# Moving the 8x8 inversion of a DeltaNet chunk from GpSimd to VectorE, with its set-up, a weight split and some filler matmuls re-ordered

## The chip, the cores and the metric

The kernel runs on one core of a Trainium2 chip. The metric is device time in microseconds of one execution. Engines: PE is TensorE (PEld its weight loads), DVE is VectorE, ACT is ScalarE, POOL is GpSimd, and SP is the queue from which nearly all DMAs are issued. Each engine runs its own instruction stream in order; streams meet only at semaphores.

## The reference

A two-layer backbone over 256 context tokens and 256 latent tokens, width 1024, in float32. Layer 0 mixes tokens by a gated linear recurrence and by a bidirectional gated DeltaNet with 8 heads, layer 1 by attention; each is followed by a squared-ReLU MLP. Each layer is modulated by vectors `c @ w_mod + b_mod`. The change lies in the DeltaNet and beside it. Its core, for each head and chunk of tokens, is the solution of a unit lower triangular system:

```python
decay = jnp.exp(jnp.where(causal, gcum[..., :, None] - gcum[..., None, :], -jnp.inf))
m = jnp.where(strict, jnp.einsum('nbhid,nbhjd->nbhij', k_beta, kc) * decay, 0.0)
rhs = jnp.concatenate([vc * bc[..., None], k_beta * jnp.exp(gcum)[..., None]], axis=-1)
sol = lax.linalg.triangular_solve(eye + m, rhs, left_side=True, lower=True, unit_diagonal=True)
...
def step(S, xs):
    v_new = u_i - jnp.einsum('bhck,bhkv->bhcv', w_i, S)
    o = jnp.einsum('bhck,bhkv->bhcv', q_i, S) + jnp.einsum('bhij,bhjv->bhiv', attn_i, v_new)
    S = S * jnp.exp(gl)[..., None, None] + jnp.einsum('bhck,bhcv->bhkv', k_i, v_new)
    return S, o
```

The kernel takes chunks of 128 tokens, so it inverts 128x128 triangular matrices.

## The kernel before

**Large products.** Each weight unit (4 blocks of 128x256 numbers) is loaded by SP into one of four `raw` slots, split by ACT (`split_hi`) and DVE (`split_lo`) into a high and a low part of a reduced float32, and multiplied on PE in three passes. `split_done` counts the splits; SP waits for it before it loads a slot again.

**DeltaNet.** After the input projections come eight steps q = 0 to 7, each for two heads and two chunks, both directions: four 128x128 matrices `d_n` (minus the strict triangle). They are inverted from small blocks to large. First every 8x8 block on the diagonal is inverted: `neighbours` on DVE picks the entries of these blocks (a masked product L2225, a reduction L2227, a product L2229), a matmul (L2994) spreads them over the partitions, ACT copies them to `near` (L1341, L1342), and `spread` on POOL does the forward substitution in two copies and 14 small operations, each waiting for the last by a semaphore (L817 to L823), and writes the block-diagonal inverse `d_t` by two large products (L830, `g_ti`). Then four levels (8, 16, 32, 64) double the block: a first product on PE (L3077), a mask on DVE (`masked`, L2212), a second product (L3086), an addition on DVE (`reduced`, L2296), a gathered copy on ACT (`gathered`, L1384), a transposition (L3104, for the last level L3108), and its copy on ACT (`flipped`, L1367, L1371). Two halves c = 0, 1 of the four matrices take turns.

**A step is a software pipeline.** While step q is inverted, step q+1 is prepared (`decay`, `k_k` L2951, `system` L2218, `neighbours`, `spread`, row sums L2976 and their exponential `d_qd` L1361, `betas` L1325), and step q-1 uses its inverse for the recurrence over the state (`k_state` L3019, L3032, `out_state` L3044, L3056, L3067; `rest_of_v` L2257, `values` L2269, `state` L2285 on DVE). Every engine's order within the step is written out by hand, as a list of calls. In odd steps the recurrence starts afresh, and `k_state` and `out_state` of its first half are left out. POOL also makes masked gates for step q+2 (`log_gates`, L803).

**Fillers.** The 24 units of modulation weights that PE multiplies during these steps are called `mod_filler` (L2599, numbers 16 to 39 of the kernel). `FILLERS` says how many go behind which point of a step; a step that it does not name has two at point 4. SP loads them in order; the fourth of a group of eight (k = 3) reuses the slot of unit "out"+1:

```python
if layer == 0 and k in (0, 2, 3):
    sp.wait_ge(split_done, SEG["out"]["unit"] + (0, 0, 1, 2)[k] + PRIME_SPLIT)
sp.wait_ge(mod_used, it * KT + (KT * first + k + 1))
...
j = (k + 2) % RAW
```

PE multiplies these units in their order as well, and waits for each one's DMA.

**Ahead of the steps,** the last bodies of the input projection run with L2 normalizations beside them (`beside(b, w)`, w = 0 to 3); there `neighbours(0)` and then `spread(0)` prepare step 0.

Of the kernel before, what the change touches and what calls it, by code (L numbers as in the profile page):

```python
# [17 lines left out]
ALU = mybir.AluOpType  # L18
ENG = mybir.EngineType

P = 128
# [129 lines left out]
BY_PE = 5 * MOD_BATCH  # L151
FILLERS = {0: {3: 2, 4: 2, 5: 2, 6: 2}, 7: {2: 2, 4: 2}}
LATE = 56
# [30 lines left out]
def build(nc, a, out):  # L184

    ctx = ExitStack()
    with ctx:
# [530 lines left out]
        def _(pool):  # L718
# [93 lines left out]
            def spread(q):  # L812

                pool.wait_ge(a_near, 2 * q + 2)
                if q:
                    pool.wait_ge(g_ti, 2 * q)
                pool.tensor_copy(t_rows[:, 1], place_of.unsqueeze(1).to_broadcast([P, 4, LOCAL]))  # L817
                glink(pool.tensor_copy(t_rows[:, 0], place_of[:, ::-1].unsqueeze(1).to_broadcast([P, 4, LOCAL])))
                t_ = t_rows.rearrange("p d i c -> p (d i) c")
                x_ = near[:, :, :, :].rearrange("p d i (c k) -> p (d i) c k", k=LOCAL)  # L820
                for k in range(LOCAL - 1, 0, -1):
                    glink(pool.tensor_tensor(t_add[:, :, 0:k], x_[:, :, 0:k, k], t_[:, :, k:k + 1].to_broadcast([P, 8, k]), ALU.mult))
                    glink(pool.tensor_tensor(t_[:, :, 0:k], t_[:, :, 0:k], t_add[:, :, 0:k], ALU.add))  # L823
                if q >= 2:
                    for c in range(2):
                        pool.wait_ge(p_x[c], turns(q - 2, LAST, c))
                m_ = C("local").rearrange("p (b c) -> p b c", c=LOCAL).unsqueeze(1).to_broadcast([P, 4, P // LOCAL, LOCAL])
                for d in range(2):
                    x_ = t_rows[:, d] if d else t_rows[:, d, :, ::-1]
                    pool.tensor_tensor(d_t[q % 2][:, d].rearrange("p i (b c) -> p i b c", c=LOCAL),  # L830
                                       x_.unsqueeze(2).to_broadcast([P, 4, P // LOCAL, LOCAL]), m_, ALU.mult).then_inc(g_ti, 1)
# [57 lines left out]
            for q in range(STEPS):  # L889
                tail, prep = q >= 1, q + 1 < STEPS  # L890
                if tail:
                    masked_scores(q - 1)
                if prep:
                    decayed_betas(q + 1)
                decayed_q(q)
                if tail:
                    decayed_values(q - 1, 0)
                if q >= 3:
                    gated(q - 3)
                if not prep:  # L900
                    pool.wait_ge(v_sc, STEPS)
                    lru_half(0)
                    lru_half(1)
                if prep:
                    spread(q + 1)
                if tail:
                    decayed_values(q - 1, 1)
                if q + 2 < STEPS:
                    log_gates(q + 2, 1)
                    log_gates(q + 2, 0)  # L910
# [13 lines left out]
        def _(act):  # L924
# [352 lines left out]
            def beside(b, w):  # L1277
# [32 lines left out]
                if b == LRU_TILES + 1 and w == 0:  # L1310
                    betas(0)
                    decay(0)
                if b == LRU_TILES + 1 and w == 2:
                    neighbours(0)
# [20 lines left out]
            def neighbours(q):  # L1335

                act.wait_ge(p_near, q + 1)
                if q:
                    act.wait_ge(g_ti, 2 * q)
                x_ = bank[R0 if q else R2][:, 0:4 * LOCAL * LOCAL].rearrange("p (i e) -> p i e", i=4)  # L1340
                act.activation(near[:, 1], x_, ACT.Copy).then_inc(a_near, 1)  # L1341
                act.activation(near[:, 0], x_[:, :, ::-1], ACT.Copy).then_inc(a_near, 1)  # L1342
# [85 lines left out]
            flipped(0, -1, 1)  # L1428
            split_hi(SEG["out"]["unit"] + 1, 1)
            betas(1)  # L1430
            for q in range(STEPS):
# [14 lines left out]
                if q >= 2:  # L1446
                    squares(q - 2)
                flipped(q, 1, 0)
                gathered(q, 1, 1)
                if prep:  # L1450
                    neighbours(q + 1)
                flipped(q, 1, 1)
                gathered(q, 2, 0)
# [8 lines left out]
                flipped(q, 2, 1)  # L1462
                if prep:
                    rows(q + 1, 0)
                if q + 2 < STEPS:
                    betas(q + 2)
                if prep:
                    gathered(q + 1, -1, 0)
                    gathered(q + 1, -1, 1)
# [248 lines left out]
        def _(dve):  # L1718
# [449 lines left out]
            def beside(b, w):  # L2168
# [33 lines left out]
                if b == LRU_TILES + 1 and w == 1:  # L2202
                    system(0)
                    for part in range(3):
                        neighbours(0, part)

# [13 lines left out]

            def neighbours(q, part):

                if part == 0:
                    dve.wait_ge(v_n, q + 1)
                    link(dve.tensor_tensor(d_b[:, :, :], d_n[q % 2][:, :, :], C("local").unsqueeze(1).to_broadcast([P, 4, P]), ALU.mult))  # L2225
                if part == 1:
                    link(dve.tensor_reduce(n_rows, d_b[:, :, :].rearrange("p i (b c) -> p i c b", c=LOCAL), mybir.AxisListType.X, ALU.add))  # L2227
                if part == 2:
                    dve.tensor_tensor(flat(d_b[:, 0:2]).rearrange("p (i r c) -> p i r c", i=4, r=LOCAL),  # L2229
                                      n_rows.unsqueeze(2).to_broadcast([P, 4, LOCAL, LOCAL]),  # L2230
                                      place_of.unsqueeze(1).unsqueeze(3).to_broadcast([P, 4, LOCAL, LOCAL]), ALU.mult).then_inc(v_near, 1)

# [81 lines left out]
            for q in range(STEPS):  # L2314
# [4 lines left out]
                masked(q, 0, 1)  # L2319
                if q == 0:  # L2320
                    split_lo(SEG["out"]["unit"] + 1, 1)
                if tail:
# [5 lines left out]
                if tail:  # L2328
                    values(q - 1, 0)
                reduced(q, 1, 0)  # L2330
                masked(q, 1, 1)
                if prep:
                    neighbours(q + 1, 0)
                scores(q)
                masked(q, 2, 0)
                reduced(q, 1, 1)
                if prep:
                    neighbours(q + 1, 1)
                    neighbours(q + 1, 2)
                if flip_turn(q):  # L2340
# [5 lines left out]
                if tail:  # L2346
                    rest_of_v(q - 1, 1)
                masked(q, 3, 0)
                reduced(q, 2, 1)
                if tail:  # L2350
                    values(q - 1, 1)
# [232 lines left out]
        def _(pe):  # L2584
# [405 lines left out]
            def neighbours(q):  # L2990
                pe.wait_ge(v_near, q + 1)
                if q:
# [171 lines left out]
            for q in range(STEPS):  # L3164
# [34 lines left out]
                if tail:  # L3199
                    out_values(t, 0)  # L3200
                    state(t, 0)
                if prep:
                    neighbours(q + 1)
                mod_filler(mods_in(q, 3))

                second_product(q, 2, 0)
                flip(q, 1, 1)
                if tail:
                    k_state(t, 1)
                    out_state(t, 1)  # L3210
# [217 lines left out]
```

## Time and profile before

| | us |
|---|---|
| median of 3 runs | 1359.39 |
| the three runs | 1357.22, 1359.39, 1359.93 |
| the profiled execution | 1357.22 |
| its span, first to last instruction | 1355.4 |
| PE busy in the span | 1314.2 (97%) |
| DVE busy | 856.0 (63%) |
| ACT busy | 696.4 (51%) |
| POOL busy | 285.6 (21%) |

The mean granted clock of PE is 0.992 of full speed. The eight steps begin at 347.75 us of the span and their last matmuls are followed by the output projection at about 562 us. A row of the timeline gives the start, the time busy, the engine, the line of the kernel and the operation, what it writes and reads, how many instructions were merged, and in brackets how long the engine stood idle before it and what ended that. Times of matmuls overlap by about 0.15 us, as they are pipelined.

### The profile page before, as it was taken

What the parts mean: (1) busy time and instruction counts of PE and PEld (TensorE: products, weight loads), DVE (VectorE), ACT (ScalarE), POOL (GpSimd) and SP (SyncE); (2) the same over time, 40 slices, a digit from 0 to 9 for tenths busy, and PEclk for the clock granted to TensorE, in tenths of its full rate; (3) what the DMA queues carried; (4) which work ended last, traced back from release to release, by engine and by line L of the source; (5) the groups of instructions that cost most, each with busy time, mean ns of one, the idle gap of its engine ahead of it and who ended that gap; (6) DMA issues with size and microseconds to landing.
All of it is one profiled execution on the core that took longest, in us unless ns stands there. A gap on an engine that the chain in (4) does not pass through costs nothing.

```text
span 1355.4 us, 27299 instructions
## 1 busy us (share of the span) xinstructions
PE 1314.2 (97%) x10946; PEld 1232.7 (91%) x10946; DVE 856.0 (63%) x1285; ACT 696.4 (51%) x1123; POOL 285.6 (21%) x368
## 2 busy tenths in 40 slices
PE   6999999999799999999999999999999999999998
PEld 4899999988578888999999999999999988999998
DVE  4754789995346756543577666566746666876663
ACT  4458888878455455422534322333226655664553
POOL 2000223310577887711100000000030000200002
PEclk8999999999899999999999999999999999999999
DMA  9722323232230111123366566555424320557662
GB/s 326 202 79 82 91 80 92 79 86 71 61 126 32 32 59 37 63 79 110 132 202 192 183 191 196 186 187 186 140 92 127 94 63 30 186 161 228 187 198 86
DMA packets 138029, 170.67 MB, mean 126 GB/s; under 512 B 10912, under 2 KB 121760, under 8 KB 137920
## 3 DMA queue, kind: packets, MB, share of 16 engines
q1 hardware_dynamic: 137312, 168.94, 39.8%
q8 instruction: 79, 1.29, 0.4%
q0 software_dynamic: 608, 0.19, 0.1%
q14 instruction: 30, 0.25, 0.1%
HBM read 168.06 MB, written 1.05 MB: 125 GB/s over the span
## 4 chain that ended last, share of the span: by engine, by line
PE 77%; DVE 10%; ACT 6%; issue 3%; POOL 2%; DMA 1%; SPq 0%; ACTq 0%; DVEq 0%; POOLq 0%
PE bank L2673 54%; PE bank L2681 4%; DVE w_lo L1730 3%; PE bank L3077 2%; PE bank L3086 2%; DVE qkv L1816 2%; ACT w_hi L929 1%; PE bank L2599 1%; POOL qkv L786 1%; PE bank L3032 1%; PE bank L3104 1%; PE bank L3343 1%; PE bank L3366 1%; DMA first_w<-in_w_mod 1%; PE bank L2951 1%
## 5 line engine op out<-in xcount | busy, mean ns | idle before, releaser
L1730 DVE TENSOR_TENSOR w_lo<-raw,w_hi 128x1024 fp32r<-128x1024 f32 x212 | 264.3, 1248 | 297.7 <-ACT w_hi L929 297.5
L929 ACT ACTIVATE w_hi<-raw 128x1024 fp32r<-128x1024 f32 x212 | 223.5, 1055 | 375.3 <-PE bank L2673 371.6
L2673 PE MATMUL bank<-h_hi,w_hi 128*128 128x256 f32 x1472 | 300.5, 282 | 5.6 <-DVE w_lo L1730 3.2
L2673 PE MATMUL bank<-h_hi,w_lo 128*128 128x256 f32 x1472 | 294.1, 278 | 0.0
L2673 PE MATMUL bank<-h_lo,w_hi 128*128 128x256 f32 x1472 | 288.7, 279 | 0.0
L2673 PEld LDWEIGHTS bank<-h_hi,w_hi 128*128 128x128 f32 x1472 | 226.0, 188 | 15.2 <-issue 10.5
L2673 PEld LDWEIGHTS bank<-h_hi,w_lo 128*128 128x128 f32 x1472 | 225.5, 188 | 0.0
L2673 PEld LDWEIGHTS bank<-h_lo,w_hi 128*128 128x128 f32 x1472 | 222.9, 189 | 0.4 <-DVE h_lo L2055 0.2
L2673 PE MATMUL bank<-hid_hi,w_hi 128*128 128x256 f32 x768 | 171.9, 278 | 0.0
L2673 PE MATMUL bank<-hid_lo,w_hi 128*128 128x256 f32 x768 | 170.8, 277 | 0.0
L2673 PE MATMUL bank<-hid_hi,w_lo 128*128 128x256 f32 x768 | 170.7, 277 | 0.0
L754 POOL TENSOR_TENSOR n_sq<-xT 128x512 f32<-128x512 f32 (+1 forms) x18 | 17.1, 952 | 569.3 <-DVE xT L1845 568.6
L2673 PEld LDWEIGHTS bank<-hid_hi,w_hi 128*128 128x128 f32 x768 | 125.3, 188 | 1.6 <-issue 1.6
L2673 PEld LDWEIGHTS bank<-hid_lo,w_hi 128*128 128x128 f32 x768 | 125.5, 188 | 0.0
L2673 PEld LDWEIGHTS bank<-hid_hi,w_lo 128*128 128x128 f32 x768 | 125.2, 188 | 0.0
L1873 DVE SCALAR_TENSOR_TENSOR late_sum<-late_w,cs,late_sum 128x1024 f32<-128x1024 f32 x70 | 87.7, 1278 | 0.0
L1367 ACT ACTIVATE d_tt<-bank 128x256 f32<-128x256 f32 x64 | 23.8, 383 | 53.5 <-PE bank L3104 53.4
L2673 PE MATMUL bank<-mix_hi,w_hi 128*128 128x256 f32 x256 | 50.7, 280 | 0.0
L1816 DVE SCALAR_TENSOR_TENSOR qkv<-bank,vec,qkv 128x510 f32<-128x510 f32 (+1 forms) x72 | 48.2, 737 | 3.4 <-ACT qkv L995 3.4
L2673 PE MATMUL bank<-mix_hi,w_lo 128*128 128x256 f32 x256 | 50.1, 277 | 0.0
L1027 ACT ACTIVATE hid_hi<-relu 128x512 f32 (+2 forms) x64 | 31.1, 518 | 36.2 <-DVE relu L1786 36.2
L786 POOL TENSOR_TENSOR qkv<-qkv,sigm 128x512 f32<-128x512 f32 x18 | 35.3, 1995 | 65.6 <-ACT sigm L1021 65.6
(376 smaller groups left out, 2488.6 us busy)
## 6 DMA issues: line engine op xcount, KB each, us to landing
raw<-in_mlp_w SPq DMA_DIRECT2D x128, 512.0 KB, 3.7
late_w<-in_w_mod SPq DMA_DIRECT2D x56, 512.0 KB, 4.4
raw<-in_even_w_in SPq DMA_DIRECT2D x48, 512.0 KB, 3.7
raw<-in_w_mod SPq DMA_DIRECT2D x24, 512.0 KB, 4.4
first_w<-in_w_mod SPq DMA_DIRECT2D x16, 512.0 KB, 11.1
raw<-in_even_w_out SPq DMA_DIRECT2D x16, 512.0 KB, 3.5
raw<-in_attn_w_qkv SPq DMA_DIRECT2D x16, 512.0 KB, 3.5
raw<-in_attn_w_o SPq DMA_DIRECT2D x8, 512.0 KB, 3.4
```

The costliest lines, as they stand in the source:

```text
L754: glink(pool.tensor_tensor(sq_[:, min(k, 1), 0:n], x_, x_, ALU.mult))
L786: pool.tensor_tensor(qkv[:, i], qkv[:, i], sigm[:, i % 2], ALU.mult).then_inc(s_silu, 1)
L929: act.activation(stored(w_hi, j, four), raw[:, j % RAW], ACT.Copy).then_inc(hi_ready, 1)
L1027: act.activation(bass_tok(hid_hi, it * 4 + (2 * pair + t), n0), relu[:, 2 * pair + t, 0:T - n0], ACT.Copy).then_inc(s_hid, 1)
L1367: act.activation(flat(d_tt[q % 2][:, 2 * c:2 * c + 2]), bank[TP[c]][:, 0:256], ACT.Copy).then_inc(a_tt[c], 1)
L1730: dve.tensor_tensor(stored(w_lo, j, four), raw[:, j % RAW], stored(w_hi, j, four).bitcast(F32), ALU.subtract).then_inc(split_done, 1)
L1816: ins = dve.scalar_tensor_tensor(out=y[:, :, o0:o0 + w_], in0=x_[:, :, i0:i0 + w_], scalar=vec[:, bass.ds(tl + (VEC[cn] + j * nt_), 1)], i ...
L1873: ins = dve.scalar_tensor_tensor(out=acc[:, :], in0=late_w[:, x % RAW], scalar=cs[:, k, v:v + 1], in1=acc[:, :], op0=ALU.mult, op1=ALU.add)
L2673: return pe.matmul(bank[2 * pair + t][:, c - n0:c - n0 + CTX], w_[:, k, t * P:(t + 1) * P], x_[:, c:c + CTX], start=(kk == 0 and first and ...
L2681: return pe.matmul(bank[2 * (j // s["upp"]) + t][:, 0:n], stored(w, j, True)[:, k, t * P:(t + 1) * P], h[:, kk, 0:n], start=(kk == 0 and f ...
L3077: mm = pe.matmul(out_, d_n[q % 2][:, 2 * c + i], slot_cols(q, 2 * c + i, LEVELS[l]), start=True, stop=True)
L3086: mm = pe.matmul(out_, d_tt[q % 2][:, 2 * c + i], d_pc[:, c, :, i], start=True, stop=True)
```

## The change

The forward substitution moves from POOL's `spread` to a new DVE function `local`, in two parts (two copies and k = 7 to 5; then k = 4 to 1). The semaphore `v_near` now counts twice a step, for `neighbours` and for `local`. DVE's `neighbours(q+1)`, three parts at two places until now, is called as one ahead of `reduced(q, 1, 0)`; on PE and ACT it comes behind `flip`/`flipped(q, 1, 1)`. On ACT, `betas(q+2)` comes ahead of `rows(q+1, 0)`. On POOL, `log_gates(q+2, 1)` comes ahead of `spread(q+1)`. The split of unit "out"+1 moves within the code of step 0: on ACT from ahead of the steps to the place ahead of `flipped(0, 1, 0)`, on DVE from behind `masked(0, 0, 1)` to behind `masked(0, 1, 1)`. The eight fillers of step 0, two at each of the points 3 to 6 until now, stand at the points 0 to 5. In the set-up, ACT's `neighbours(0)` goes from w = 2 to w = 3, and DVE's `local(0)` is called at w = 3.

```diff
@@ -149,7 +149,7 @@
...
 BY_PE = 5 * MOD_BATCH
-FILLERS = {0: {3: 2, 4: 2, 5: 2, 6: 2}, 7: {2: 2, 4: 2}}
+FILLERS = {0: {0: 1, 1: 2, 2: 1, 3: 2, 4: 1, 5: 1}, 7: {2: 2, 4: 2}}
 LATE = 56
@@ -811,16 +811,7 @@
...
-                pool.wait_ge(a_near, 2 * q + 2)
-                if q:
-                    pool.wait_ge(g_ti, 2 * q)
-                pool.tensor_copy(t_rows[:, 1], place_of.unsqueeze(1).to_broadcast([P, 4, LOCAL]))
-                glink(pool.tensor_copy(t_rows[:, 0], place_of[:, ::-1].unsqueeze(1).to_broadcast([P, 4, LOCAL])))
-                t_ = t_rows.rearrange("p d i c -> p (d i) c")
-                x_ = near[:, :, :, :].rearrange("p d i (c k) -> p (d i) c k", k=LOCAL)
-                for k in range(LOCAL - 1, 0, -1):
-                    glink(pool.tensor_tensor(t_add[:, :, 0:k], x_[:, :, 0:k, k], t_[:, :, k:k + 1].to_broadcast([P, 8, k]), ALU.mult))
-                    glink(pool.tensor_tensor(t_[:, :, 0:k], t_[:, :, 0:k], t_add[:, :, 0:k], ALU.add))
+                pool.wait_ge(v_near, 2 * q + 2)
                 if q >= 2:
@@ -901,12 +892,13 @@
...
                     lru_half(1)
+                if q + 2 < STEPS:
+                    log_gates(q + 2, 1)
                 if prep:
...
                 if q + 2 < STEPS:
-                    log_gates(q + 2, 1)
                     log_gates(q + 2, 0)
@@ -1310,7 +1302,7 @@
...
                     decay(0)
-                if b == LRU_TILES + 1 and w == 2:
+                if b == LRU_TILES + 1 and w == 3:
                     neighbours(0)
@@ -1336,7 +1328,7 @@
...
                 if q:
-                    act.wait_ge(g_ti, 2 * q)
+                    act.wait_ge(v_near, 2 * q)
                 x_ = bank[R0 if q else R2][:, 0:4 * LOCAL * LOCAL].rearrange("p (i e) -> p i e", i=4)
@@ -1426,7 +1418,6 @@
...
             flipped(0, -1, 1)
-            split_hi(SEG["out"]["unit"] + 1, 1)
             betas(1)
@@ -1445,11 +1436,13 @@
...
                     squares(q - 2)
+                if q == 0:
+                    split_hi(SEG["out"]["unit"] + 1, 1)
                 flipped(q, 1, 0)
                 gathered(q, 1, 1)
+                flipped(q, 1, 1)
                 if prep:
                     neighbours(q + 1)
-                flipped(q, 1, 1)
                 gathered(q, 2, 0)
@@ -1460,11 +1453,10 @@
...
                 flipped(q, 2, 1)
-                if prep:
-                    rows(q + 1, 0)
                 if q + 2 < STEPS:
...
                 if prep:
+                    rows(q + 1, 0)
                     gathered(q + 1, -1, 0)
@@ -2201,8 +2193,9 @@
...
                     system(0)
-                    for part in range(3):
-                        neighbours(0, part)
+                    neighbours(0)
+                if b == LRU_TILES + 1 and w == 3:
+                    local(0)
@@ -2218,17 +2211,32 @@
...
-            def neighbours(q, part):
-
-                if part == 0:
-                    dve.wait_ge(v_n, q + 1)
-                    link(dve.tensor_tensor(d_b[:, :, :], d_n[q % 2][:, :, :], C("local").unsqueeze(1).to_broadcast([P, 4, P]), ALU.mult))
-                if part == 1:
-                    link(dve.tensor_reduce(n_rows, d_b[:, :, :].rearrange("p i (b c) -> p i c b", c=LOCAL), mybir.AxisListType.X, ALU.add))
-                if part == 2:
-                    dve.tensor_tensor(flat(d_b[:, 0:2]).rearrange("p (i r c) -> p i r c", i=4, r=LOCAL),
-                                      n_rows.unsqueeze(2).to_broadcast([P, 4, LOCAL, LOCAL]),
-                                      place_of.unsqueeze(1).unsqueeze(3).to_broadcast([P, 4, LOCAL, LOCAL]), ALU.mult).then_inc(v_near, 1)
+            def neighbours(q):
+
+                dve.wait_ge(v_n, q + 1)
+                link(dve.tensor_tensor(d_b[:, :, :], d_n[q % 2][:, :, :], C("local").unsqueeze(1).to_broadcast([P, 4, P]), ALU.mult))
+                link(dve.tensor_reduce(n_rows, d_b[:, :, :].rearrange("p i (b c) -> p i c b", c=LOCAL), mybir.AxisListType.X, ALU.add))
+                dve.tensor_tensor(flat(d_b[:, 0:2]).rearrange("p (i r c) -> p i r c", i=4, r=LOCAL),
+                                  n_rows.unsqueeze(2).to_broadcast([P, 4, LOCAL, LOCAL]),
+                                  place_of.unsqueeze(1).unsqueeze(3).to_broadcast([P, 4, LOCAL, LOCAL]), ALU.mult).then_inc(v_near, 1)
+
+            def local(q, k1=LOCAL - 1, k0=0):
+
+                if k1 == LOCAL - 1:
+                    dve.wait_ge(a_near, 2 * q + 2)
+                    if q:
+                        dve.wait_ge(g_ti, 2 * q)
+                    link(dve.tensor_copy(t_rows[:, 1], place_of.unsqueeze(1).to_broadcast([P, 4, LOCAL])))
+                    link(dve.tensor_copy(t_rows[:, 0], place_of[:, ::-1].unsqueeze(1).to_broadcast([P, 4, LOCAL])))
+                t_ = t_rows.rearrange("p d i c -> p (d i) c")
+                x_ = near[:, :, :, :].rearrange("p d i (c k) -> p (d i) c k", k=LOCAL)
+                for k in range(k1, k0, -1):
+                    link(dve.tensor_tensor(t_add[:, :, 0:k], x_[:, :, 0:k, k], t_[:, :, k:k + 1].to_broadcast([P, 8, k]), ALU.mult))
+                    ins = dve.tensor_tensor(t_[:, :, 0:k], t_[:, :, 0:k], t_add[:, :, 0:k], ALU.add)
+                    if k > 1:
+                        link(ins)
+                if k0 == 0:
+                    ins.then_inc(v_near, 1)
@@ -2317,8 +2325,6 @@
...
                 masked(q, 0, 1)
-                if q == 0:
-                    split_lo(SEG["out"]["unit"] + 1, 1)
                 if tail:
@@ -2327,16 +2333,15 @@
...
                     values(q - 1, 0)
+                if prep:
+                    neighbours(q + 1)
                 reduced(q, 1, 0)
                 masked(q, 1, 1)
-                if prep:
-                    neighbours(q + 1, 0)
+                if q == 0:
+                    split_lo(SEG["out"]["unit"] + 1, 1)
                 scores(q)
...
                 reduced(q, 1, 1)
-                if prep:
-                    neighbours(q + 1, 1)
-                    neighbours(q + 1, 2)
                 if flip_turn(q):
@@ -2345,8 +2350,12 @@
...
                     rest_of_v(q - 1, 1)
+                if prep:
+                    local(q + 1, LOCAL - 1, 4)
                 masked(q, 3, 0)
                 reduced(q, 2, 1)
+                if prep:
+                    local(q + 1, 4, 0)
                 if tail:
@@ -2988,7 +2997,7 @@
...
             def neighbours(q):
-                pe.wait_ge(v_near, q + 1)
+                pe.wait_ge(v_near, 2 * q + 1)
                 if q:
@@ -3199,12 +3208,12 @@
...
                     state(t, 0)
+                mod_filler(mods_in(q, 3))
+
+                second_product(q, 2, 0)
+                flip(q, 1, 1)
                 if prep:
                     neighbours(q + 1)
-                mod_filler(mods_in(q, 3))
-
-                second_product(q, 2, 0)
-                flip(q, 1, 1)
                 if tail:
```

## Rows read from the trace of the kernel before

**Rows 1.** Stretches: length, busy (x count) of PE, PEld, DVE, ACT, POOL; clock, DMA

```profile
403.80:431.30 27.50, 26.41 (x223) 23.94 (x222) 17.28 (x41) 13.98 (x34) 19.84 (x33) 1.00 0.12 40
...
365.00:371.40 6.40, 5.76 (x32) 3.40 (x36) 1.39 (x4) 0.87 (x3) 3.00 (x12) 0.50 0.36 95
```

**Rows 2.** Who waited for whom, TensorE, 345 to 540 us: total, times, longest

```profile
PE bank L2994 <- DVE d_b L2229: 5.3, 7, 2.8
...
PE bank L2599 <- DMA raw<-in_w_mod: 1.5, 2, 0.9
```

**Rows 3.** TensorE in order of time, set-up and step 0

```profile
347.75 1.00 PE L3077 MATMUL bank<-d_t,d_n 128*128 128x128 f32 x4 [3.12 <-POOL d_t L830]
...
355.52 0.41 PE L3104 MATMUL bank<-cst,d_tc 128*128 128x128 f32 x2 [2.34 <-ACT d_tc L1384]
...
361.57 0.61 PE L3077 MATMUL bank<-d_t,d_n 128*128 128x128 f32 x4
...
368.65 1.23 PE L3086 MATMUL bank<-d_pc,d_tt 128*128 128x128 f32 x4
...
380.21 0.61 PE L3077 MATMUL bank<-d_t,d_n 128*128 128x128 f32 x4
```

**Rows 4.** TensorE in order of time, steps 1 and 2

```profile
390.18 0.61 PE L3077 MATMUL bank<-d_t,d_n 128*128 128x128 f32 x4
...
403.29 0.66 PE L3005 MATMUL bank<-cst,qkv 128*128 128x128 f32 x4 [0.69 <-ACT d_qd L1361]
...
403.78 0.61 PE L3077 MATMUL bank<-d_t,d_n 128*128 128x128 f32 x4
...
406.39 0.66 PE L3104 MATMUL bank<-cst,d_tc 128*128 128x128 f32 x4 [0.22 <-ACT d_tf L1371]
...
417.16 0.61 PE L3077 MATMUL bank<-d_t,d_n 128*128 128x128 f32 x4
```

**Rows 5.** VectorE in order of time, steps 0 to 2

```profile
360.44 0.41 DVE L2296 TENSOR_TENSOR d_t<-d_t,bank 128x256 f32<-128x256 f32 x1
...
388.98 0.41 DVE L2296 TENSOR_TENSOR d_t<-d_t,bank 128x256 f32<-128x256 f32 x1
...
399.70 0.42 DVE L2296 TENSOR_TENSOR d_t<-d_t,bank 128x256 f32<-128x256 f32 x1 [0.24 <-PE bank L3086]
...
415.07 0.41 DVE L2296 TENSOR_TENSOR d_t<-d_t,bank 128x256 f32<-128x256 f32 x1
```

**Rows 6.** VectorE's groups by line and shape: total busy, mean ns of one

```profile
L2225 DVE TENSOR_TENSOR d_b<-d_n,cst 128x512 f32<-128x512 f32 x8 | 10.1, 1262 | 0.0
...
L2227 DVE TENSOR_REDUCE vec<-d_b 128x32 f32<-128x512 f32 x8 | 8.7, 1082 | 0.0
...
L2229 DVE TENSOR_TENSOR d_b<-vec 128x256 f32<-128x256 f32 x8 | 4.1, 517 | 0.3
...
L2148 DVE TENSOR_TENSOR xc<-l_b,gy 128x512 f32<-128x512 f32 x8 | 5.5, 692 | 0.3
...
L2305 DVE SCALAR_TENSOR_TENSOR qkv<-qkv,vec 128x256 f32<-128x256 f32 x12 | 11.1, 960 | 0.0
...
L2076 DVE SCALAR_TENSOR_TENSOR sp_p<-sp_p,sp_b 128x64 f32<-128x64 f32 x7 | 1.6, 225 | 0.2
```

**Rows 7.** ScalarE in order of time, set-up and step 1

```profile
341.97 1.28 ACT L1148 ACT_TABLE_LOAD   x1
...
403.13 1.64 ACT L1325 ACTIVATE d_b<-cst,beta,sp_x 128x128 f32<-128x128 f32 x4
```

**Rows 8.** GpSimd in order of time, set-up and step 2

```profile
345.15 2.46 POOL L830 TENSOR_TENSOR d_t<-vec,cst 128x512 f32<-128x512 f32 x2
...
429.48 1.04 POOL L803 TENSOR_TENSOR d_gu<-cst,g_hi 128x512 fp32r<-128x512 f32 x1
```

**Rows 9.** The page's costliest groups: the split of a weight unit on VectorE

```profile
L1730 DVE TENSOR_TENSOR w_lo<-raw,w_hi 128x1024 fp32r<-128x1024 f32 x212 | 264.3, 1248 | 297.7 <-ACT w_hi L929 297.5
```

**Rows 10.** DMA issues, 353 to 362 us: count, KB, us to landing

```profile
raw<-in_w_mod SPq DMA_DIRECT2D x1, 512.0 KB, 3.4
```

More of the change, by code:

```diff
@@ L3201, in _ @@
                     state(t, 0)
-                if prep:
-                    neighbours(q + 1)
                 mod_filler(mods_in(q, 3))
@@ L3207, in _ @@
                 flip(q, 1, 1)
+                if prep:
+                    neighbours(q + 1)
                 if tail:
```

## The prediction

> **What bounds the kernel now.** I read the granted clock and the waits of TensorE first, then the eight DeltaNet steps in order of time on each engine, since the edits lie in these steps and the set-up ahead of them. In a middle step TensorE is busy for 26.41 of 27.50 us at full clock, VectorE for 17.28 and GpSimd for 19.84 [rows 1]. So a step is TensorE's time plus a few holes in it: something moved off TensorE's path gains at most a hole, and something put on it costs all of its length. The holes that the change can close are the wait of L2994 for the last part of `neighbours`, 5.3 us in seven steps, 2.8 of it in step 0 [rows 2]; a wait of 1.5 us for modulation weights [rows 2]; and 2.34 us at the start of step 0 [rows 3]. In steps 1 to 6 the first hole is 5.3 - 2.8 = 2.5 us in all. The others of a step are 0.69 and 0.22 us behind ScalarE [rows 4].
>
> **Part 1: the set-up.** `neighbours(0)` of ScalarE goes behind the last two L2 roots, so its copies end where the table load now begins, 341.97 [rows 7]. The local inversion (two copies, fourteen small linked operations) moves from GpSimd to VectorE. The nearest VectorE operations with a link take 0.225 us at 64 columns [rows 6]; sixteen are at most 3.6 us. From about 342.3 that is 345.9, where GpSimd now starts to spread at 345.15 [rows 8]. TensorE waits for this spread already (3.12 us [rows 3]), so the lateness counts: +0.8 us, 0.3 to 1.2.
>
> **Part 2: step 0.** One modulation unit slips into the 2.34 us hole, at no cost, and two more take what `betas(1)` gains by no longer standing behind `split_hi`. But the split of unit "out"+1 moves behind `neighbours(1)`, and the load of the fourth modulation unit waits for that split, since it reuses the slot (`load_mod`, k = 3). The new fillers ask for this unit after `k_q(0)`, ahead of L3077 at 361.57 [rows 3]. When can it be there? `reduced(0,1,0)`, now at 360.44 [rows 5], comes behind the three operations of `neighbours`, 1.262 + 1.082 + 0.517 = 2.86 us [rows 6], so it ends at 363.7; a masked product and ScalarE's copy add about 0.5; the two halves of the split at most 1.25 each [rows 9]; issue 0.2 and landing 3.4 us [rows 10]: 370.3. TensorE stands for nearly 9 us. It then starts at half clock, as it did from 365.0 to 371.4 behind the 2.8 us wait, at 0.50 [rows 1, 2]. At that pace the filler (0.9), the first product, transposition and second product (2.2) and two more fillers (1.9) bring it to 375.4 for the product that now starts at 368.65 [rows 3]: +6.7. From there to the end of the step four units fewer are left (2.0 us), no wait for weights (1.5), and less at half clock (1.3), and L2994 comes in (0.55): +2.5 at that place. The step ends as the later ones do (part 4), but with 0.9 more, as its fillers hid ScalarE's wait until now: +3.5. Step 0: +6.0 us. If the unit landed in time only some 1 us would be left; a longer spell at half clock gives +8.
>
> **Part 3: `neighbours` as one block ahead of `reduced(q,1,0)`.** In-order VectorE makes `reduced`, and behind it `gathered` and the first product of level 2, late by 2.86 us [rows 6]. Now `reduced` starts at 388.98 in step 1 and takes 0.41; TensorE comes for it at 390.18: 0.79 us spare. In step 2 it starts at 415.07 and is wanted at 417.16: 1.68 spare [rows 4, 5]. Odd steps lack `out_state` in front of it and even ones have it, so three steps lose 2.07 and three 1.18: 9.7 us, less the 2.5 of waits that end: +7.2. Without any collision with GpSimd the first operation would take 0.692 like L2148 of the same shape [rows 6] and the block 2.29: six steps lose 0.57 less each, +3.8; with another collision each, +10. I take +7.2, as the means were measured beside the same GpSimd work.
>
> **Part 4: the end of a step.** Two things come late here.
> ScalarE now does `betas(q+2)` (1.64 us [rows 7]) before the row exponential for which TensorE already waits 0.69 us at L3005 [rows 4]. Some 0.3 us of the betas lie beside the row sums, the rest is new: 1.3 us, less the 0.22 at L3104 [rows 4] that vanishes as `d_tf` is no longer late: +1.1 a step in steps 1 to 5.
> The other is `spread`. The second half of the local inversion starts behind `reduced(q,2,1)`, at 400.1 in step 1's time [rows 5], and needs eight operations of at most 0.225: 1.7 us. At that moment GpSimd, released by the same row sums, starts the two operations of `log_gates(q+2,1)`, 1.04 us each [rows 8]. Where VectorE reads two tensors of SBUF while GpSimd works, it is held up: L2305 takes 0.960 us on average, twice what 256 columns from PSUM take (0.41 and 0.42 for L2296 [rows 5]), and L2225 takes 1.262 against 0.692 [rows 6]. If both GpSimd operations get between the eight, the inversion ends at 403.9; two spreads in 2.46 us [rows 8] make 406.4. L3077 wants the result at 403.78 [rows 4]: +2.6, less 0.22, +2.4. This covers ScalarE's lateness, they are not added. So +2.4 in five steps, 12.0 us; with no such hold-up 5 x 1.1 = 5.5. Step 6 has neither `betas` nor `log_gates`: 401.8 + 2.46 is 0.5 past 403.78: +0.5. Part: +12.5, 6 to 15. I take the upper, as the held-up rows are the like of it: SBUF operands, same neighbour.
> The Trainium skill (SBUF — State Buffer, "SBUF: two separate sides") says that a VectorE operation with two SBUF inputs and a GpSimd operation exclude each other for a whole instruction. By that rule part 4 is +12.5, without it +6; L2225's 1.262 against 0.692 agrees with the rule.
>
> The 5 us of small operations that leave GpSimd gain nothing: TensorE waits for it in no step but the set-up. The rest of the inversion on VectorE (two copies, six operations, 1.8 us) lies in an idle stretch ahead of `masked(q,3,0)`, and would cost only what exceeds it.
>
> **Sum.** 0.8 + 6.0 + 7.2 + 12.5 = +26.5 us. The profiled execution took 1357.22 us (span 1355.4), which is also the fastest of three; the median is 2.2 above. 1357.2 + 26.5 = 1383.7 us.
>
> **Rivals.**
> - No alternation with GpSimd: part 4 is +6.0, the sum +20.0, 1377.2 us. For it: the small operations have gaps and GpSimd's may be served differently. Against it: rows of L2305 and L2225. Chance 0.2.
> - The unit's load is hidden after all, as the SP queue or the split runs ahead: step 0 costs 1, 1378.7 us. Against it: the wait on `split_done` and the order of VectorE are in the code. Chance 0.08.
> - The new holes bring the half clock into later steps too. It came behind waits of 3.12 and 2.8 us [rows 2, 3], not behind 2.34. If it came once in each of steps 1 to 5, each with a spell like that of 6.4 us [rows 1], half of it lost, 16 us more: about 1400 us. The new holes of 2.1 and 2.6 us lie near this border. Chance 0.12.
> - Faster: the block of `neighbours` is over before TensorE comes. The place is `reduced(q,1,0)`; it decides from a block of 0.79 us down in odd steps and 1.68 in even ones. Then only the closed holes count, 5.3 + 1.5 + 1.5 for the fillers: 1348.9 us. Against it: even uncontended, the reduction alone takes 1.082 [rows 6]. Chance 0.06; no change by such gains against such losses, 0.04.
>
> **How the numbers follow.** The forecast itself has 0.5, with its own range 1375 to 1392 (parts 3 and 4 at their bounds in opposite directions). The range 1369 to 1398 takes in the first two rivals at the low end of their other terms and part of the third; outside are the two cases at or under the present time (0.1) and the clock in all steps (about 0.08). A measurement here tells 0.2% (2.7 us) from no change: faster 0.06, same 0.04, slower 0.9.
>
> **What would show it.** Part 1: the wait of the first L3077 for L830 grows from 3.12 to about 4. Part 2: L2599 waits once for 8 to 9 us in step 0, right behind `k_q(0)`, and the clock is 0.5 behind it. Part 3: L2994 has no wait; L3077 waits for L2296 or ScalarE for its gathered copy, 2.1 and 1.2 us in turn. Part 4: L3005 waits 1.9 to 2.0 us for `d_qd`, L3077 then about 1.3 for `d_t` of GpSimd; the small VectorE operations show some of a microsecond among others of 0.2. The forecast is wrong if the block or the filler's wait is absent, or if the clock falls in later steps.

## The result and the profile after

The changed kernel took 1393.41 us (median of three runs, 1392.30 to 1395.88), the kernel before 1359.39: a ratio of 1.0257, 95% interval 1.023 to 1.0286. It is slower by 34 us. The profiled executions took 1393.43 and 1357.22 us; their spans, 1391.3 and 1355.4, differ by 35.9 us. The readings below divide these 35.9 us up.

On the page of the changed kernel TensorE's busy time rose from 1314.2 to 1324.6 us, by 10.4, although it has the same 10946 matmuls, and GpSimd has 128 instructions fewer, which VectorE has more:

```profile
span 1391.3 us, 27306 instructions
...
PE 1324.6 (95%) x10946; PEld 1242.3 (89%) x10946; DVE 888.4 (64%) x1413; ACT 697.5 (50%) x1123; POOL 254.1 (18%) x240
```

The waits of TensorE in the steps, 345 to 590 us (total, times, longest), answer to [rows 2]:

```profile
PE bank L3014 <- ACT d_qd L1353: 12.7, 7, 2.0
PE bank L3086 <- POOL d_t L821: 10.4, 8, 3.9
PE bank L3086 <- DVE d_t L2304: 9.7, 6, 2.1
PE bank L2608 <- DMA raw<-in_w_mod: 8.8, 1, 8.8
```

The wait of L2994 (now L3003) is gone, the hole of 2.34 us at L3104 has shrunk to 0.41, and the six waits of 0.23 us for `d_tf` are gone. Four others have come or grown: at L3014 for ScalarE's row exponential (4.1 us before), at L3086 for GpSimd's spread (3.1 before, all of it in the set-up), at L3086 for `reduced` of VectorE (none before), and one of 8.8 us at a filler (1.5 before). These four are 41.6 us against 8.7, 32.9 more; the holes that closed, 5.3, 1.9 and 1.4 us, make it 24.3. Another 1.0 us lies ahead of the steps. The remaining 10.6 us stand in no wait. They match the 10.4 us by which the busy time of the same matmuls rose, and what made them slower is the clock. These are TensorE's rows for 345 to 600 us (length, busy time, granted clock), before and then after:

```profile
345.00:600.00 255.00, 236.01 (x1954) 0.98 0.18 60
```

```profile
345.00:600.00 255.00, 211.44 (x1651) 0.93 0.16 52
```

A clock of 0.93 over 255 us, where only the levels 1.2 and 2.4 GHz (0.5 and 1) occur, is 2 x 0.07 x 255 = 36 us at the lower one; 0.98 is 10 us. (The two rows do not hold the same work, but what the earlier kernel has more of in its row is output projection, and that runs at full clock in both.) In the 26 us more TensorE was idle for a small part and ran at half speed for the rest, which costs it up to half of them. The clocks are rounded to 0.01, so each product is right to within 3 us.

TensorE in order of time, set-up and step 0, against [rows 3]:

```profile
349.54 1.20 PE L3086 MATMUL bank<-d_t,d_n 128*128 128x128 f32 x4 [3.90 <-POOL d_t L821]
...
373.05 1.08 PE L2608 MATMUL bank<-raw,cs 128*32 128x256 f32 x8 [8.82 <-DMA raw<-in_w_mod]
374.06 1.22 PE L3086 MATMUL bank<-d_t,d_n 128*128 128x128 f32 x4
...
378.37 1.13 PE L3095 MATMUL bank<-d_pc,d_tt 128*128 128x128 f32 x4
...
389.24 0.95 PE L3086 MATMUL bank<-d_t,d_n 128*128 128x128 f32 x4 [0.91 <-POOL d_t L821]
```

The first L3086 waits 3.90 instead of 3.12 us, and the matmuls behind it run at half clock for longer than before: TensorE's row for 348.50 to 355.50 us has a clock of 0.51, where the kernel before had 0.57 from 347.50 to 351.50 and full clock behind that. The filler L2608 stands for 8.82 us, and behind it the products take twice as long (1.22 for 0.61). The step's last first product starts at 389.24 instead of 380.21. Steps 1 and 2, against [rows 4]:

```profile
402.65 0.78 PE L3086 MATMUL bank<-d_t,d_n 128*128 128x128 f32 x4 [2.12 <-DVE d_t L2304]
...
418.03 0.66 PE L3014 MATMUL bank<-cst,qkv 128*128 128x128 f32 x4 [2.02 <-ACT d_qd L1353]
419.71 0.72 PE L3086 MATMUL bank<-d_t,d_n 128*128 128x128 f32 x4 [1.02 <-POOL d_t L821]
420.23 1.05 PE L3117 MATMUL bank<-cst,d_t 128*128 128x128 f32 x4
...
435.24 0.71 PE L3086 MATMUL bank<-d_t,d_n 128*128 128x128 f32 x4 [0.72 <-DVE d_t L2304]
```

At 402.65 and 435.24 TensorE waits for `reduced(q,1,0)`, at 418.03 for `d_qd` and at 419.71 for `d_t`. The four transpositions at 420.23 take 1.05 us where they took 0.60: half clock. The stretches at the ends of steps 0 to 5 (TensorE's rows; the second number is its busy time, the third-last its clock), and ahead of them those behind the waits for `reduced` in steps 1 and 3:

```profile
403.00:407.00 4.00, 4.00 (x24) 0.57 0.00 0
465.50:469.50 4.00, 3.87 (x34) 1.00 0.00 0
```

```profile
389.50:393.00 3.50, 3.50 (x19) 0.51 0.00 0
420.00:424.00 4.00, 4.00 (x24) 0.57 0.02 4
450.50:454.50 4.00, 3.04 (x16) 0.57 0.02 4
481.50:485.50 4.00, 3.62 (x19) 0.57 0.00 0
514.00:518.00 4.00, 3.64 (x31) 1.00 0.00 0
543.00:547.00 4.00, 3.62 (x19) 0.57 0.01 4
```

Five of the six ends run at about half clock, that of step 4 at full, behind the same two holes (2.03 and 0.96 us). The wait for `reduced` is 2.12 us in step 1 and in step 3, and only in step 1 does the clock fall behind it. VectorE in step 1, against [rows 5]:

```profile
399.17 0.68 DVE L2217 TENSOR_TENSOR d_b<-d_n,cst 128x512 f32<-128x512 f32 x1
...
401.01 1.26 DVE L2219 TENSOR_TENSOR d_b<-vec 128x256 f32<-128x256 f32 x1
402.19 0.41 DVE L2304 TENSOR_TENSOR d_t<-d_t,bank 128x256 f32<-128x256 f32 x1
...
413.71 0.99 DVE L2234 TENSOR_TENSOR vec<-near,vec 128x32 f32<-128x32 f32 x1
414.75 0.97 DVE L2235 TENSOR_TENSOR vec<-vec 128x32 f32<-128x32 f32 x1
415.75 0.20 DVE L2234 TENSOR_TENSOR vec<-near,vec 128x24 f32<-128x24 f32 x1
```

and GpSimd beside it:

```profile
413.62 1.04 POOL L803 TENSOR_TENSOR d_gu<-cst,g_hi 128x512 fp32r<-128x512 f32 x1 [11.64 <-PE bank L2985]
414.62 1.04 POOL L803 TENSOR_TENSOR d_gl<-cst,g_lo 128x512 fp32r<-128x512 f32 x1
417.10 2.46 POOL L821 TENSOR_TENSOR d_t<-vec,cst 128x512 f32<-128x512 f32 x2 [1.44 <-DVE vec L2235]
```

The block of `neighbours` (399.17 to 402.19) stands ahead of `reduced`. Beside other GpSimd work L2217 takes only 0.68 here, and L2219 takes 1.26. Over all eight calls the block's three operations take 0.88, 1.09 and 0.94 us. In the local inversion the operations at 413.71 and 414.75 take 0.99 and 0.97 us, one for each of the two operations of `log_gates`, and the six behind them about 0.2 each. So `spread` starts at 417.10, and `d_t` is there when the second part of it ends.

### The profile page after: what moved, and what is told of

Same layout as the page of the kernel before. It is cut to its first block, busy times and chain, and to the rows that moved or that the text cites. A ratio compares the mean times of both kernels' runs of the same rounds, so it can differ in the third digit from the quotient of the medians.

```text
span 1391.3 us, 27306 instructions
## 1 busy us (share of the span) xinstructions
PE 1324.6 (95%) x10946; PEld 1242.3 (89%) x10946; DVE 888.4 (64%) x1413; ACT 697.5 (50%) x1123; POOL 254.1 (18%) x240
## 3 DMA queue, kind: packets, MB, share of 16 engines
HBM read 168.06 MB, written 1.05 MB: 122 GB/s over the span
## 4 chain that ended last, share of the span: by engine, by line
PE 75%; DVE 9%; ACT 5%; issue 5%; POOL 4%; DMA 1%; SPq 0%; DVEq 0%; ACTq 0%; POOLq 0%
PE bank L2682 55%; PE bank L2690 4%; DVE w_lo L1722 2%; PE bank L3086 2%; POOL d_t L821 1%; PE bank L3095 1%; DVE qkv L1808 1%; ACT w_hi L921 1%; PE bank L2608 1%; DMA first_w<-in_w_mod 1%; PE bank L3352 1%; PE bank L3375 1%; PE bank L3065 1%; POOL qkv L786 1%; PE bank L2945 1%
## 5 line engine op out<-in xcount | busy, mean ns | idle before, releaser
L3086 PE MATMUL bank<-d_t,d_n 128*128 128x128 f32 x256 | 44.7, 300 | 20.2 <-POOL d_t L821 10.4
L3086 PEld LDWEIGHTS bank<-d_t,d_n 128*128 128x128 f32 x256 | 36.5, 205 | 28.2 <-issue 17.0
```

Of the source, the lines that this page charges most:

```text
L3086: mm = pe.matmul(out_, d_n[q % 2][:, 2 * c + i], slot_cols(q, 2 * c + i, LEVELS[l]), start=True, stop=True)
```

## The experiments

Each kernel is the changed one with edits undone, unless it is said to be the kernel before with parts done. Medians are of the timed and the profiled execution; ratios are to the kernel before, run on the same chip. The kernel before took 1359.4 us beside the changed kernel, 1357.0 and 1357.2 beside the experiments, and 1355.6 beside the last one. So a gain that is given in us against the 1393.4 of the changed kernel is uncertain by some 3 us; the waits are read in the traces and do not hang on it. TensorE's wait for the first modulation weights, at the start of the kernel, also differs between the executions, from 2.3 to 4.7 us, whatever was edited.

**ScalarE's order undone.**

```diff
-                if q + 2 < STEPS:
-                    betas(q + 2)
                 if prep:
                     rows(q + 1, 0)
+                if q + 2 < STEPS:
+                    betas(q + 2)
```

> The changed kernel with one edit undone: on ScalarE the row exponential (d_qd) comes ahead of the betas again. Theory A (the end of a step is set by the later of two chains, and GpSimd's spread is the later one): the wait of TensorE for d_qd falls from 2.03 to 0.69 us in six steps, and the wait for d_t behind it grows from 0.96 to about 2.3, so the sum of both stays near 3.0 and the time stays within 4 us of 1393.4. Theory B (ScalarE's order costs its 1.34 us by itself): six times 1.34, so 8 us less, 1385; with the half clock behind these holes gone too, 1378.

Measured: 1398.47 us (1393.20 to 1400.06), ratio 1.030, interval 1.0275 to 1.0325.

```profile
PE bank L3087 <- POOL d_t L821: 18.3, 8, 3.9
...
PE bank L3015 <- ACT d_qd L1353: 4.8, 7, 0.7
```

What the row exponential gives back, 12.7 to 4.8 us, the wait for GpSimd's `d_t` takes, 10.4 to 18.3. The sum is the same to 0.1 us, and the profiled execution equals that of the changed kernel (1393.20 against 1393.43). The median is 5 us above it, one more than theory A allows, and on the far side of theory B, which is out: undoing ScalarE's order alone gains nothing. TensorE's clock from 345 to 600 us was 0.91, for 0.93; why three of the four executions took 1398 to 1400 us stays open.

**GpSimd's order undone.**

```diff
-                if q + 2 < STEPS:
-                    log_gates(q + 2, 1)
                 if prep:
                     spread(q + 1)
                 if tail:
                     decayed_values(q - 1, 1)
                 if q + 2 < STEPS:
+                    log_gates(q + 2, 1)
                     log_gates(q + 2, 0)
```

> The changed kernel with one edit undone: on GpSimd log_gates(q+2, 1) comes behind spread(q+1) again. Theory A: nothing runs on GpSimd beside the second half of the local inversion, its operations of 1.0 us fall to 0.2, the inverse is there 1.6 to 2 us earlier, and the wait for d_t (0.96 us in steps 0 to 5) is gone, while the 2.03 us for d_qd stay: 6 us less, 1387, and less still if the half clock of these places goes (down to 1378). Theory B (the slow operations of VectorE are not due to GpSimd): they stay at 1.0 us and the time stays at 1393.

Measured: 1383.75 us (1382.75 to 1392.11), ratio 1.0208, interval 1.0169 to 1.0248. The local inversion's operations of 32 and 24 columns on VectorE (total busy, mean ns of one), first in the changed kernel, then here:

```profile
L2235 DVE TENSOR_TENSOR vec<-vec 128x32 f32<-128x32 f32 x8 | 6.4, 800 | 0.3
...
L2234 DVE TENSOR_TENSOR vec<-near,vec 128x24 f32<-128x24 f32 x8 | 4.6, 578 | 0.3
```

```profile
L2233 DVE TENSOR_TENSOR vec<-near,vec 128x24 f32<-128x24 f32 x8 | 1.6, 196 | 0.3
L2234 DVE TENSOR_TENSOR vec<-vec 128x32 f32<-128x32 f32 x8 | 1.6, 194 | 0.3
```

0.800 and 0.578 us fall to 0.194 and 0.196 us. Nothing about them was changed, only what GpSimd does beside them. The waits for GpSimd's `d_t` fall from 10.4 to 4.6 us, and the time by some 10 us (7 by the ratios; one of the four executions was at 1392). In the traces the spans differ by 10.6 us: the wait for `d_t` gives 5.8 and the wait for `reduced` takes 1.5 of them back, TensorE's busy time is 4.0 less, and 2.1 are those first weights. Theory A held.

**Both undone.**

> The changed kernel with both edits undone that the two kernels before it undo singly. Theory A (two chains, the later one counts): the gain is larger than the sum of the two single ones: both waits of a step's end go back to 0.69 and 0.2, 2.1 us in six steps, 13 us, and the six spells at half clock behind them vanish, some 1.5 us each, 9 more: 1370 to 1373. Theory B (each edit has a cost of its own): the gain is the sum of the single gains.

Measured: 1379.22 us (1377.58 to 1387.81), ratio 1.0176, interval 1.0135 to 1.0216. Against 1393.4 that is 14 us, where the single ones gave 10 and, by the profiled executions, 0. The spread of four executions does not tell 14 from 10, but the waits do. The two at a step's end, for `d_qd` and for GpSimd's `d_t`, were 23.1 us in the changed kernel, 23.1 and 17.3 with one order undone, and are 14.4 (4.8 and 9.6) with both: 8.7 less, where the single ones gave 0 and 5.8. So the gain is larger than their sum, as theory A has it, but 6 to 9 us short of its number. TensorE in steps 1 and 2:

```profile
413.23 0.66 PE L3014 MATMUL bank<-cst,qkv 128*128 128x128 f32 x4 [0.69 <-ACT d_qd L1352]
414.69 0.68 PE L3086 MATMUL bank<-d_t,d_n 128*128 128x128 f32 x4 [0.80 <-POOL d_t L821]
...
429.12 0.71 PE L3086 MATMUL bank<-d_t,d_n 128*128 128x128 f32 x4 [1.26 <-DVE d_t L2304]
```

A wait of 0.8 us for `d_t` is left at the end of each step. It comes from the move itself, as the kernels further below with the inversion on GpSimd and the later `neighbours` do not have it (from the end of step 1 on, one wait of 0.24 us). On GpSimd the inversion ran on while VectorE did the rest; on VectorE its second half stands in line behind `masked(q,3,0)` and `reduced(q,2,1)`, which I take for the reason. Here I had counted 0.2.

**VectorE's block undone** (three parts at the old two places).

```diff
-                if prep:
-                    neighbours(q + 1)
                 reduced(q, 1, 0)
                 masked(q, 1, 1)
+                if prep:
+                    neighbours(q + 1, 0)
...
                 reduced(q, 1, 1)
+                if prep:
+                    neighbours(q + 1, 1)
+                    neighbours(q + 1, 2)
```

> The changed kernel with one edit undone: VectorE's neighbours in three parts at its old places, not as a block ahead of reduced(q, 1, 0); TensorE and ScalarE keep the later place. Theory A: TensorE's waits for d_t of VectorE, 9.7 us in steps 1 to 6, are gone, none comes back at L3003, and in step 0 the split and so the filler's unit come 3 us earlier (8.8 to about 6): 13 us less, 1380, or 1377 if half-clock time goes with it. Theory B (the block is needed so that the later chain of near, local inversion and spread is in time): the waits move to L3003 or to the d_t of GpSimd, and the time stays above 1388.

Measured: 1376.15 us (1373.64 to 1377.44), ratio 1.0126, interval 1.0099 to 1.0153.

```profile
PE bank L3021 <- ACT d_qd L1353: 12.7, 7, 2.0
PE bank L3093 <- POOL d_t L821: 9.9, 8, 3.9
PE bank L2615 <- DMA raw<-in_w_mod: 6.5, 1, 6.5
```

The 9.7 us for `reduced` are gone, none appears for L2994's data, and the filler waits 6.5 for 8.8 us: 17 us less than the changed kernel, 4 more than theory A's 1380, and in its sense. The waits explain 12 of them; the spans differ by 16.3, of which 2.3 are TensorE's busy time and 1.8 the first weights. The later place on TensorE alone suffices.

**The split undone** (both halves at their old places, new fillers kept).

```diff
             flipped(0, -1, 1)
+            split_hi(SEG["out"]["unit"] + 1, 1)
             betas(1)
...
-                if q == 0:
-                    split_hi(SEG["out"]["unit"] + 1, 1)
```

> The changed kernel with one edit undone: both halves of the split of unit out+1 at their old places, the fillers where the change puts them. Theory A (the filler behind k_q(0) waits for its unit because the load waits for this split): the 8.8 us at the filler are gone; TensorE then waits 2.5 us for reduced(0, 1, 0) in their place, and about half of the 10.2 us at half clock goes too: 8 to 9 us less, 1385. Theory B (the wait only covers a chain that ends later in step 0 anyway): the wait moves to d_t of GpSimd at the end of step 0 and less than 3 us are gained.

Measured: 1388.29 us (1385.50 to 1392.13), ratio 1.0236, interval 1.0215 to 1.0257.

```profile
356.49 0.41 PE L3112 MATMUL bank<-cst,d_tc 128*128 128x128 f32 x2 [1.28 <-ACT d_tc L1376]
...
365.64 0.71 PE L3085 MATMUL bank<-d_t,d_n 128*128 128x128 f32 x4 [1.53 <-DVE d_t L2303]
```

No filler waits. TensorE waits 1.28 us at L3112 and 1.53 us for `reduced(0,1,0)` instead, 2.4 more than before in these two, so 6.4 us net; 5 to 7 us came out, 3 by the ratios, whose intervals overlap. Theory A's mechanism held, its size of 8 to 9 was too large.

**All four undone.** What is left of the change is the inversion on VectorE, the later `neighbours` of TensorE and ScalarE, the fillers and the set-up.

> The changed kernel with four edits undone at once: ScalarE's order, VectorE's block, the split, GpSimd's order. What is left of the change: the local inversion on VectorE, the later neighbours of TensorE and ScalarE, the new fillers and the set-up. Theory A: these four carry all of the loss; the rest gains 5.3 us of waits for L2994, 1.5 for DMA and 1.5 by the filler in the early hole, and loses 0.8 in the set-up and about 1 us at the end of six steps, where the local inversion on VectorE is still later than it was on GpSimd: within 4 us of the kernel before, 1353 to 1359, and little time at half clock. Theory B (the inversion on VectorE is dear by itself): 1365 or more.

Measured: 1357.40 us (1353.43 to 1359.31), ratio 0.9996, interval 0.9982 to 1.001. Theory A held: these four edits carry the loss, and the rest, with its gains and losses, comes to nothing. (What it consists of is seen two kernels on.) TensorE's clock from 345 to 600 us is 0.99.

**The kernel before with the later `neighbours` of TensorE and ScalarE alone.**

```diff
-                if prep:
-                    neighbours(q + 1)
                 mod_filler(mods_in(q, 3))
 
                 second_product(q, 2, 0)
                 flip(q, 1, 1)
+                if prep:
+                    neighbours(q + 1)
```

> The kernel before with one part of the change alone: TensorE and ScalarE take neighbours(q+1) behind flip(q, 1, 1). VectorE, GpSimd and the fillers are as before. Theory A (a hole of TensorE is worth its length): the waits for L2994, 5.3 us, fall under 0.5, nothing new comes, and the half clock of step 0 behind the longest of them goes: 5 to 7.5 us less than before, 1350 to 1352. Theory B (the later copies make spread late, so that the holes come back at the end of the step): no change, 1357.

Measured: 1351.77 us (1349.31 to 1354.39), ratio 0.9956, interval 0.9943 to 0.997. It is faster than both kernels, by 5.4 us against 1357.16 of the kernel before on its chip. The waits for L2994's data (5.3 us) are gone and theory A held. The half clock of step 0 did not go, against what I had added to it: the spell came earlier in the step.

**The same, with the new fillers too.**

> The kernel before with two parts of the change alone: the later neighbours of TensorE and ScalarE, and the new places of the eight fillers, with the split at its old place. Theory A: to the gain of the later neighbours come the 1.5 us of waits for the modulation weights and 1.5 of the 2.34 us hole ahead of L3104 that a filler takes: 8 to 10 us less than before, 1347 to 1349. Theory B (early fillers only delay the chain decay, k_k, system by their own length): no gain over the later neighbours alone.

Measured: 1354.00 us (1350.00 to 1358.82, 12 runs), ratio 0.9973, interval 0.9955 to 0.999. Theory A's 8 to 10 us did not come; there is no gain over the former. The hole has only moved:

```profile
376.13 1.20 PE L3077 MATMUL bank<-d_t,d_n 128*128 128x128 f32 x4 [2.41 <-POOL d_t L830]
```

With its fillers done early TensorE is at the end of step 0 before GpSimd's `spread`, waits 2.41 us and runs on at half clock (1.20 us for a first product). Neither theory named this; B's result held, by another way.

This kernel also tells what the move in the title costs by itself: the one with all four undone differs from it only by the inversion on VectorE, with its set-up. That one took 1357.40 us and this one 1354.00, on the same chip, 3.4 us less (10 and 12 executions, the intervals of the ratios overlap a little). TensorE waits for GpSimd's `d_t` 9.6 us there and 5.8 here.

**Dummy work in the holes of the changed kernel.**

```diff
                 mod_filler(mods_in(q, 6))
+                if prep:
+                    pe.wait_ge(a_tt[0], turns(q, LAST, 0) - 1)
+                    for i in range(12):
+                        pe.transpose(bank[TP[0]][:, 0:P], C("ident"), C("ident"))
                 tokens(q, 0)
+                for i in range(6 if prep else 0):
+                    pe.transpose(bank[TP[0]][:, 0:P], C("ident"), C("ident"))
                 flip(q, LAST, 0)
```

> The changed kernel, with dummy work for TensorE in the two holes at the end of steps 0 to 6 and nothing else changed: twelve transpositions of the identity (about 0.11 us each) ahead of tokens(q, 0), where it waits 2.03 us for d_qd, and six behind it, where it waits 0.96 us for d_t. They write a bank that flip(q, LAST, 0) overwrites; the output stays as it is. Theory A (the changed kernel loses some 11 us to half clock, most of it behind these holes): the spells of 3.4 us at half clock behind the step ends go, 1.7 us each in six steps: 8 to 10 us less, 1384, though TensorE has more to do. Theory B (the time goes with the waits alone and the clock is of no account): no gain, 1393 to 1395.

Measured: 1386.63 us (1384.10 to 1390.13), ratio 1.0229, interval 1.0203 to 1.0255.

```profile
389.50:393.00 3.50, 2.99 (x24) 1.00 0.00 0
420.00:424.00 4.00, 4.00 (x38) 1.00 0.00 0
403.50:407.50 4.00, 4.00 (x24) 0.57 0.00 0
```

```profile
415.44 1.47 PE L3239 MATMUL bank<-cst 128*128 128x128 f32 x12
417.62 0.66 PE L3014 MATMUL bank<-cst,qkv 128*128 128x128 f32 x4 [0.72 <-ACT d_qd L1353]
418.12 0.82 PE L3242 MATMUL bank<-cst 128*128 128x128 f32 x6
419.31 0.68 PE L3086 MATMUL bank<-d_t,d_n 128*128 128x128 f32 x4 [0.38 <-POOL d_t L821]
419.83 0.60 PE L3117 MATMUL bank<-cst,d_t 128*128 128x128 f32 x4
```

At the ends of steps 0 and 1 the clock is 1.00 where it was 0.51 and 0.57; the four transpositions at 419.83 take 0.60 again. Behind the hole for `reduced` in step 1, which was not filled, it is 0.57 as before. The kernel is faster with 126 matmuls more: by 7 us against 1393.4, by 6.2 in the spans, but by 4 in the ratios, whose intervals overlap, so the size is uncertain. Seen over 345 to 600 us the clock is 0.96 for 0.93, some 15 us less at the lower level, of which half is 7.6 us. Theory A's mechanism held in the rows; its 8 to 10 us were a little too many.

## Why the prediction was right, and where it was not

The predicted time was 1383.7 us in a range of 1369 to 1398; measured were 1393.4. The direction and the four mechanisms were right; the sum was 10 us short, and the time lies in the range by its width. Between the profiled executions the change cost 36.2 us, for 26.5.

- Part 1, +0.8: the wait grew by 0.78. The projection ahead of the steps also ended 1.0 us later (the first L3077 is 1.79 later in all); TensorE's waits for the first modulation weights, at the start of the kernel, were 4.7 instead of 3.4 us in this execution.
- Part 2, +6.0: the wait of nearly 9 us was 8.82, the spell at half clock behind it came, and the second product forecast for 375.4 came at 378.37, 1.8 of it from the later start. Between the first product of step 0 and that of step 1 there are now 39.7 us, before 32.5: +7.2 for 6.0. The excess of 1.2 lies ahead of that second product, as from there to step 1 it was -0.7, as forecast. The longer half clock at the start of the step is in this stretch; the forecast had no term for it. It is not certain that the change caused it: behind the same wait of 3.13 us TensorE had a clock of 0.52 from 346 to 353 us in the kernel with the later `neighbours` alone, and of 0.57 from 348 to 352 us only in the one with the new fillers.
- Part 3, +7.2: the waits for `reduced` are 9.7 us, as worked out, with 1.7 to 2.1 us in odd and 0.7 to 1.5 in even steps; less 2.5. There was luck in it: the block took 2.92 us for 2.86, but its first operation 0.88 for 1.26 and its last 0.94 for 0.52.
- Part 4, +12.5: TensorE waits 2.02 us at L3014 (forecast 1.9 to 2.0) and 0.96 at L3086 (about 1.3), so +2.1 a step and not 2.4: 10.4, and 0.5 in step 6 as forecast: 10.9 for 12.5. The alternation with GpSimd is in the rows of VectorE one to one, and the kernel with `log_gates` behind `spread` shows its cause. The rule of the Trainium skill (SBUF — State Buffer, "SBUF: two separate sides") that the prediction named, by which the two exclude each other for a whole instruction, agrees: 0.96 to 1.03 us for 0.20.
- What failed is the term for the clock. The sum had half clock in step 0 alone, as before, and put the spells in later steps aside as a rival (16 us, chance 0.12), as none came behind 2.34 us in step 0. The runs showed them behind waits of 2.0 and 1.0 us with 0.66 us of work between them, at five of six step ends, and in step 1 behind 2.12 us. These six stretches have 20 us at the lower clock (each row's length times twice what its clock lacks to 1), worth some 10 us. With 1.0 and 1.2 more in parts 1 and 2 and 1.6 less in part 4 the sum becomes 37, against 36. So two cases I had kept apart came together: the forecast's waits in full, and this rival at more than half of its price. With dummy work in the holes the stretches at half clock at the step ends vanish, and 4 to 7 us come back.
- That "the small operations that leave GpSimd gain nothing" was right, but that VectorE takes them for nothing wasn't: 0.8 us a step remain with both orders undone.

It stays open why the end of step 4 ran at full clock behind the same holes as the others, and step 3 behind the same 2.12 us as step 1. So the runs show that such holes can bring the half clock, and not how long a hole must be for it.

## What to carry to other kernels

In a hand-written pipeline whose matmul engine is full, look for the slack of each operation in front of which something is put, and not for the busy share of its engine: VectorE was 37% idle in a middle step, and a block of 2.9 us with 0.8 us of slack behind it still cost the difference each time. When two chains end at one place, undoing one can show nothing, as with ScalarE's order; undo both. Add to the price of each hole on TensorE what the clock takes behind it, and take what is cheap and certain: one call moved on TensorE and ScalarE gave 0.4%, and the move of the inversion itself cost 0.2 to 0.3%.

## What the runs showed of the hardware

A small linked VectorE operation that takes 0.20 us (24 or 32 columns) takes 0.96 to 1.03 when GpSimd is in one of 1.04 us. It gets its turn before GpSimd's next: two GpSimd operations in a row held up two of the chain, one each. Operations with one of their two inputs in PSUM (L2205, L2304) stayed at 0.41 to 0.42 beside the same GpSimd work. TensorE's granted clock fell to half behind two waits of 2.0 and 1.0 us close together at five of six places, and stayed full when dummy transpositions left 0.72 and 0.38 us of them. The Trainium skill (TensorE: Matmul & The Clock Gate, "What's actually happening") has the clock gate released by activity; the filled holes agree.
